# Input projections as three products of rounded parts, with the residual kept in DRAM

## The diff under test

Each weight tile and each activation tile is split into a part rounded to fp32r ("high", a ScalarE copy) and the remainder ("low", a VectorE subtraction), and each exact float32 product becomes three fp32r products: high by high, low by high, high by low. The weights' high halves go to three buffers of 512 columns (two of them over `sums`), the remainders replace the weights in the ring. The activations' high parts are written over the residual `xT`, the remainders over `hT`. So the residual is kept in DRAM: copied there at the start, loaded back after the last input projection, and stored again after the output stage of each layer, which ends with a wait for these stores. The first projection runs its two products with the high activations ahead of the gates, and the third after them. The ring is loaded two projections ahead.

```diff
--- before.py
+++ after.py
@@ -82,7 +82,7 @@
 
 
     rest = iter(range(NPROJ))
-    plan = [("norm",), ("proj", next(rest)), ("gates",), ("ada", 0)]
+    plan = [("norm",), ("first_high",), ("gates",), ("proj", next(rest)), ("ada", 0)]
 
     def fill(n=1):
         plan.extend(("proj", next(rest)) for _ in range(n))
@@ -123,7 +123,7 @@
     spread, ada = [], iter(range(1, ADA_LAYER))
     for n, st in enumerate(plan):
         spread.append(st)
-        if n >= 3 and st[0] in ("proj", "l2sum", "l2row", "prep", "decay") and not ("u", 1, 0) in spread:
+        if n >= 4 and st[0] in ("proj", "l2sum", "l2row", "prep", "decay") and not ("u", 1, 0) in spread:
             t = next(ada, None)
             if t is not None:
                 spread.append(("ada", t))
@@ -161,7 +161,7 @@
     return sum(1 for t in range(i) if on_dve(t) == dve)
 
 
-def first_block(nc, stream, cols, gates_w, lru_w, mk, bf, xT, sums, CST, cond_in, ada_in, mod):
+def first_block(nc, stream, cols, gates_w, lru_w, mk, bf, xT, xT_at, xs, xs_in, sums, sums_at, CST, cond_in, ada_in, mod):
     ctx = ExitStack()
     with ctx:
         def sb(name, shape, dt=F32):
@@ -183,6 +183,7 @@
         mixed = sb("mixed", [P, NMIX, S])
         lat = sb("lat", [P, QL + KVL, S])
         kpe = sb("kpe", [P, S])
+        ring_at = nc.sbuf_base
         ring = sb("ring", [P, RING, SLOT])
         col = sb("col", [P, NCOL])
         wgate = sb("wgate", [P, KD, 8])
@@ -233,6 +234,11 @@
         high_q = over("mixed_high_heads", [P, MH, S], arena_at)
         high = [high_h[:, t, :] if t < 4 else high_q[:, t - 4, :] if t < 12 else high_h[:, t - 8, :] for t in range(NMIX)]
         wsplit = over("wsplit", [P, 2, 2, SLOT], arena_at + 8 * 512 * 4)
+        ring_low = over("ring_low", [P, RING, SLOT], ring_at)
+        x_high = over("x_high", [P, KD, S], xT_at)
+        x_low = high_h
+        half_high = [sb("half_high", [P, SLOT // 2], F32R)[:]] + [
+            over(f"half_high{n}", [P, SLOT // 2], sums_at + n * SLOT * 2)[:] for n in range(2)]
 
         sm = sb("sm", [P, 512])
 
@@ -268,7 +274,7 @@
             "l2_row l2_done prep_mm prep_v first_mm inv_v u_mm u_sb x_mm wn_mm wn_sb vn_mm vn_sb state_mm "
             "state_v osq_a osum_v opow_p on_v ot_mm gdn_done cond_in cond_a ada_v ada_out lat_sq lat_sum lat_sqrt lat_rec lat_row lat_done "
             "lru_mm lru_sig lru_a lru_v rope_mm rope_v s_mm max_v exp_a soft2_v t_mm pt_v pt_a pv_mm mla_done out_mm x_done "
-            "slot_used high_p low_p w_high w_low").split()}
+            "slot_used high_p low_p w_high w_low half_mm hi_w lo_w h_high h_low x_back x_out").split()}
         w_ready = [sem(f"w_ready{r}") for r in range(RING)]
         ada_ready = [sem(f"ada_ready{r}") for r in range(2)]
         allsems = list(s.values()) + w_ready + ada_ready
@@ -337,15 +343,27 @@
                                       ada_in[bass.ds(layer * ADA_LAYER + t, 1)].rearrange("a p n -> p (a n)")
                                       ).then_inc(ada_ready[t % 2], 16)
 
-                    at_slot = 0
+                    at_slot = 2
+                    load_slot(0)
+                    load_slot(1)
                     for st in PLAN:
                         if st[0] == "ada":
                             load_ada(st[1])
-                        elif st[0] == "proj" and SLOT_AT[st] == at_slot:
+                        elif st[0] == "proj" and st[1] + 2 == at_slot and at_slot < NPROJ:
                             load_slot(at_slot)
                             at_slot += 1
                     for j in range(at_slot, NSLOT):
+                        if j == NPROJ + RING - 1:
+                            sp_.wait_ge(s["proj_mm"], NPROJ)
+                            sp_.wait_ge(xs_in, 16)
+                            sp_.dma_start(xT[:].rearrange("p k n -> p (k n)"), xs[bass.ds(layer, 1)].rearrange("a p n -> p (a n)")
+                                          ).then_inc(s["x_back"], 16)
                         load_slot(j)
+                    for k in range(0, KD, 2):
+                        sp_.wait_ge(s["x_done"], k + 2)
+                        sp_.dma_start(xs[bass.ds(layer + 1, 1)].rearrange("a p n -> p (a n)")[:, k * S:(k + 2) * S],
+                                      xT[:, k:k + 2, :].rearrange("p k n -> p (k n)")).then_inc(s["x_out"], 16)
+                    sp_.wait_ge(s["x_out"], 16 * (KD // 2))
 
 
                 @block.tensor
@@ -385,18 +403,38 @@
                                           wgate[:, k, :], start=(k == 0), stop=(k == KD - 1))
                         last.then_inc(s["gates_mm"], 1)
 
+                    def weight_high(i, k):
+
+                        return half_high[(2 * i + k // 4) % 3][:, (k % 4) * P:(k % 4 + 1) * P]
+
+                    def high_products(i, k):
+                        if k % 4 == 0:
+                            pe.wait_ge(s["lo_w"], 2 * i + k // 4 + 1)
+                        b = bank[i % 2][:]
+                        ins = mm(b, weight_high(i, k), x_high[:, k, :], start=(k == 0), stop=False)
+                        if k == 0:
+                            release(ins)
+                        mm(b, ring_low[:, i % RING, k * P:(k + 1) * P], x_high[:, k, :], start=False, stop=False)
+
+                    def first_high():
+                        for k in range(KD):
+                            pe.wait_ge(s["h_high"], k + 1)
+                            high_products(0, k)
+
                     def proj(i):
                         b = bank[i % 2]
                         if i >= 2:
                             proj_emptied(pe, i - 2)
                         if i < NPROJ:
-                            w = slot(SLOT_AT[("proj", i)])
                             for k in range(KD):
+                                wh = weight_high(i, k)
                                 if i == 0:
-                                    pe.wait_ge(s["h_ready"], k + 1)
-                                last = mm(b[:], w[:, k * P:(k + 1) * P], hT[:, k, :], start=(k == 0), stop=(k == KD - 1))
-                                if k == 0:
-                                    release(last)
+                                    pe.wait_ge(s["h_low"], k + 1)
+                                else:
+                                    high_products(i, k)
+                                last = mm(b[:], wh, x_low[:, k, :], start=False, stop=(k == KD - 1))
+                                if k == 3:
+                                    last.then_inc(s["half_mm"], 1)
                             used = True
                         elif i < UK0:
                             t = i - UQ0
@@ -658,7 +696,8 @@
                                 last = mm(bank[o % 2][:], wl[:, c], mh, start=False, stop=(half == 1 and k == 7))
                             last.then_inc(s["out_mm"], 1)
 
-                    do = {"norm": norm, "gates": gates, "proj": proj, "decay": decay, "l2sum": l2sum, "l2row": l2row,
+                    do = {"norm": norm, "first_high": first_high, "gates": gates, "proj": proj, "decay": decay,
+                          "l2sum": l2sum, "l2row": l2row,
                           "prep": prep, "first": first, "u": u, "x": x_, "wn": wn, "value": value, "state": state,
                           "gdnout": gdnout, "latsum": latsum, "latrow": latrow, "lrugate": lrugate, "rope": rope}
                     for name, *args in PLAN:
@@ -682,6 +721,21 @@
                     def norm():
                         act.wait_ge(s["norm_sum"], 1)
                         af(hs, bank[7][:, 0:4], ACT.Sqrt, bias=epsc, scale=1.0 / D).then_inc(s["norm_sqrt"], 1)
+                        weights_high(0)
+                        for k in range(KD):
+                            act.wait_ge(s["h_ready"], k + 1)
+                            af(x_high[:, k, :], hT[:, k, :], ACT.Copy).then_inc(s["h_high"], 1)
+
+                    def weights_high(i):
+
+                        act.wait_ge(w_ready[i % RING], 16 * (i // RING + 1))
+                        for half in range(2):
+                            n = 2 * i + half
+                            if half == 0 and i >= 2:
+                                act.wait_ge(s["proj_mm"], i - 1)
+                            if half == 1 and i >= 1:
+                                act.wait_ge(s["half_mm"], i)
+                            af(half_high[n % 3], ring[:, i % RING, half * 512:half * 512 + 512], ACT.Copy).then_inc(s["hi_w"], 1)
 
                     def gates():
 
@@ -712,6 +766,8 @@
 
                     def proj(i):
                         b = bank[i % 2]
+                        if i + 1 < NPROJ:
+                            weights_high(i + 1)
                         if i < GZ0:
                             act.wait_ge(s["conv_step"], 4 * (i + 1))
                             h = i % 4
@@ -887,6 +943,20 @@
                         for k in range(KD):
```

(24 more changed lines are left out.)

## The computation

```python
D_MODEL, SEQ, DEPTH = 1024, 512, 2
# first_block, for each of its two layers l, in outline
h = rmsnorm(x, norm_gain[l])          # 512 x 1024
p = h @ w_in[l]                       # 512 x 4808: q, k, v, 8 gates, gate z, latents, rope key, z, lru x, lru z
...
x = x + mixed @ w_out[l]              # mixed is 512 x 2048
```

## Where the time went without the edit

| what | value |
|---|---|
| time, median of 3 runs | 2818.56 us (2816.64 to 2826.01) |
| the profiled execution | time 2823.97 us, span 2822.1 us |
| granted TensorE clock, mean | 0.943 |
| TensorE matmul | 2601.9 us busy, 92% |
| TensorE weight load | 1629.7 us, 58% |
| VectorE | 1284.6 us, 46% |
| ScalarE | 943.2 us, 33% |
| GpSimd | 341.9 us, 12% |
| DMA | 394.23 MB, mean 140 GB/s |

### One profiled run, no edit

How to read it: one execution, slowest core, us unless ns; L and a number is a source line. 1 busy time by engine, 2 the same in 40 slices (tenths; PEclk the granted TensorE clock), 3 DMA queues, 4 the chain that set the end, 5 groups by cost and what they waited for, 6 DMA issues and landing times. The chain is left out here.

```text
span 2822.1 us, 30139 instructions
## 1 busy us (share of the span) xinstructions
PE 2601.9 (92%) x10110; PEld 1629.7 (58%) x10110; DVE 1284.6 (46%) x2141; ACT 943.2 (33%) x1515; POOL 341.9 (12%) x352
## 2 busy tenths in 40 slices
PE   6798999999679999999969998996899999999978
PEld 3456754458445675444745444354566667676657
DVE  4564212453365431045342227423766666666633
ACT  3201223323220112233230205101166666666630
POOL 0000000220000000021000000000133333333420
PEclk9799999999789999999979998896999999999989
DMA  3240112102133101120221210012589999999955
GB/s 140 110 152 31 38 45 75 60 16 75 70 112 134 60 31 52 60 75 1 90 99 52 67 45 0 0 38 83 215 319 356 360 353 346 359 359 354 367 196 194
DMA packets 83092, 394.23 MB, mean 140 GB/s; under 512 B 18480, under 2 KB 18608, under 8 KB 64688
## 3 DMA queue, kind: packets, MB, share of 16 engines
q1 hardware_dynamic: 63120, 359.29, 34.2%
q0 software_dynamic: 19872, 33.60, 3.1%
HBM read 391.77 MB, written 39.85 MB: 153 GB/s over the span
## 5 line engine op out<-in xcount | busy, mean ns | idle before, releaser
L397 PE MATMUL bank<-hT,ring 128*128 128x512 f32 x1216 | 550.8, 610 | 7.4 <-DMA ring<-in_stream 5.2
L397 PEld LDWEIGHTS bank<-hT,ring 128*128 128x128 f32 x1216 | 234.7, 197 | 288.7 <-issue 286.6
L2424 DVE TENSOR_TENSOR weights_low<-expert_weights,weights_high 128x1024 fp32r<-128x1024 f32 x272 | 327.6, 1225 | 159.2 <-ACT weights_high L2176 158.9
L2176 ACT ACTIVATE weights_high<-expert_weights 128x1024 fp32r<-128x1024 f32 x272 | 288.1, 1060 | 125.8 <-PE ps L2087 104.1
L2108 PE MATMUL ps<-expert_weights,gT 128*128 128x512 f32 x544 | 246.1, 595 | 1.5 <-ACT gT L2192 1.5
L2085 PE MATMUL ps<-weights_high,xb_parts 128*128 128x512 f32 x544 | 243.2, 447 | 3.1 <-DVE xb_parts L2430 3.1
L2086 PE MATMUL ps<-weights_low,xb_parts 128*128 128x512 f32 x544 | 216.2, 397 | 0.0
L2087 PE MATMUL ps<-weights_high,xb_parts 128*128 128x512 f32 x544 | 216.2, 397 | 0.0
L2254 POOL COPY toki<-tok_all 128x1 int32 (+1 forms) x70 | 82.0, 1172 | 677.3 <-DVE tok_all L2419 672.2
L2108 PEld LDWEIGHTS ps<-expert_weights,gT 128*128 128x128 f32 x544 | 98.1, 190 | 100.2 <-issue 98.4
L1448 PE MATMUL ps<-hT,ring 128*128 128x512 f32 (+1 forms) x352 | 133.2, 536 | 0.0
(11 more groups left out here) (464 smaller groups left out, 3981.9 us busy)
## 6 DMA issues: line engine op xcount, KB each, us to landing
expert_weights<-in_expert_up SPq DMA_DIRECT2D x68, 2048.0 KB, 11.6
ring<-in_stream SPq DMA_DIRECT2D x160, 512.0 KB, 3.5
expert_weights<-in_expert_down SPq DMA_DIRECT2D x68, 1024.0 KB, 7.0
lat<-in_ada SPq DMA_DIRECT2D x48, 512.0 KB, 3.8
expert_weights<-expert_rows SPq DMA_DIRECT2D x8, 2048.0 KB, 20.0
expert_weights<-in_stream SPq DMA_DIRECT2D x6, 512.0 KB, 6.8
arena<-in_const SPq DMA_DIRECT2D x1, 2432.0 KB, 14.1
xT<-in_x SPq DMA_DIRECT2D x2, 1024.0 KB, 6.1
```

The costliest lines, as they stand in the source:

```text
L397: last = mm(b[:], w[:, k * P:(k + 1) * P], hT[:, k, :], start=(k == 0), stop=(k == KD - 1))
L2176: af(hup[:, cols], wup[:, u % UN, cols], ACT.Copy).then_inc(s["hup_a"], 1)
L2424: v.tensor_tensor(lup[:, u % UN, cols], wup[:, u % UN, cols], hup[:, cols], ALU.subtract).then_inc(s["lup_v"], 1)
```

## Measured

The kernel now needs 1.6% less time.

The kernel takes 2775.6 us (median of 4 runs, 2768.57 to 2780.14) against 2817.6 us before in the same comparison: ratio 0.9841, 95% interval 0.9815 to 0.9866, or 42 us less. The profiled execution took 2777.74 us, its span is 2775.9 us and its mean granted clock 0.934 (0.943 before). The forecast was 2774 us.

What follows compares the result with a forecast made beforehand. TensorE was taken as the bound for most of the time in the input projections. The sum -105 + 46 + 6 + 3 = -50 us gave 2769 us, and 5 us for filler made 2774 us, range 2735 to 2812.

Steps and rivals of the forecast that it cites:

- 105 us off TensorE: All 76 input projections: three rounded products cost 0.69 us against 0.85 us for an exact one, 105 us less on TensorE.
- 22 us of them hidden by VectorE in the layers' early parts: Early in each layer: saving of four projections forgone (6 us), another 5 us lost over the next eight.
- 24 us up to the first l2 sums: Each layer up to its first l2 sums: 12 us lost to VectorE's added remainders and TensorE stalls.
- 6 us at the start: Kernel start: saving the residual from DRAM to DRAM ahead of the masks delays it by some 6 us.
- 3 us for the last stores: End of each layer: waiting for the last store adds 1.5 us a layer.
- 5 us for shorter filler: Inverse: shorter filler between its dependent steps may expose some 5 us more.
- The saving of the first four projections: Early in each layer: the saving of four projections was counted as forgone, 6 us.
- the second tile's: Early in each layer: the second tile's remainders stand behind the gates' small steps in VectorE's order, so TensorE stalls.
- The reload is hidden: After the last projection: the residual's reload hides behind the latent projections, at no cost.
- The slow side: Weight tiles split only as buffers free, behind VectorE queues: 1.5 us on 76 projections, 114 us, about 2888 us; slower: 0.09.

## Looking back

### Why the prediction was right, and which of its terms were mis-sized

The kernel took 2775.6 us where 2774 us was forecast. The forecast's sum was: 105 us off TensorE, 22 us of them hidden by VectorE in the layers' early parts, 33 us of new waits (24 us up to the first l2 sums, 6 us at the start, 3 us for the last stores), 5 us for shorter filler.

- **The main cause: the products are cheaper.** One exact float32 product of 128x128 by 128x512 costs 0.86 us at full clock (two records, 0.43 us apart), three fp32r products 0.69 us, and TensorE bounds most of a layer. Shown: with one float32 product of the high parts in place of the three in 74 of the 76 projections, and everything else of the change kept, the kernel took 2855.2 us. The form of the product is thus worth 79.6 us, and the rest costs 37.6 us against the 2817.6 us of before: 79.6 - 37.6 = 42 us, the measured gain. The Trainium skill, "FP8 and Floating Point Precision", section "TensorE Precision Notes", has true FP32 as four passes through the array; the trace agrees in so far as 0.86 us are 3.7 times the 0.231 us between fp32r products.
- **Mis-sized: 105 us off TensorE.** The form of the product alone, in those 74 projections, took 2608.8 - 2512.4 = 96.4 us off its busy time (with the float32 product, and with the three); between the kernel before and the changed one it fell by 89.5 us. The price at full clock was right; the forecast applied it as if the clock stayed as it was. The mean granted clock fell from 0.943 to 0.934, which with two levels, full and half, is 2 x 0.057 x 2822 = 322 us at half before and 2 x 0.066 x 2776 = 366 us after. An fp32r product at half takes 0.427 us in place of 0.231 us, so 44 us more of it cost at most 44 x 0.46 = 20 us. By the distances between starts less of it fell on these products: 105 of the changed kernel's stand at the lower clock (105 x 0.196 = 21 us) and 31 of the kernel before (31 x 0.424 = 13 us), 8 us more.
- **Right in kind, mis-sized and partly misplaced: part of the saving is hidden where VectorE sets the pace.** From the gates to the first l2 sums of layer 1 VectorE is busy 44.61 of 49.18 us. Of the 96.4 us, 79.6 us reach the time: 17 us do not, where 22 had been counted as hidden. Those 22 us were put into the layers' early parts, from the first matmul to the prep steps. There TensorE is 33.7 us less busy with three products than with one, and 26.0 us of them are gained: 8 us hidden. The saving of the first four projections had been given up whole, but 8.7 us of it arrive, 7.8 us in layer 1 (2.8 us of these by a clock that happened to be lower) and 0.9 us in layer 2. The forecast did not see another such place: between the delta rule's prep steps VectorE is busy 40.90 of 41.44 us, and 2.6 us of the 5.3 us that the price gives are gained in each layer. Without the third product of each tile nothing was gained there, and 1.79 us a projection behind them.
- **Mis-sized: new work and waits, 33 us counted, 37.6 us measured.** Against the kernel before, the two layers up to the first l2 sums are 37.3 us longer with the float32 product kept, where 24 us had been counted; the start adds 5.2 us, and later stretches give 5.6 us back. With the three products they are 13.3 and 15.3 us longer. In layer 1 this is TensorE's waits: 25.8 us, before 12.2 us. Without VectorE's subtractions for the weight remainders the kernel took 2741.2 us, 34 us less, 19 us of it up to the first l2 sums. Not all waits are theirs: TensorE waits 10.50 us for the fourth tile of a layer, which the profile puts down to VectorE's remainders, and without them it still waited 8.98 us, for the high halves that ScalarE makes behind its part of the decay. The forecast gave ScalarE no term, as it has room: busy 177 of the first 735 us before, yet its order holds this tile back. What moving these copies ahead of the decay is worth was not tested.
- **Missed: the place of the first tile's remainders.** The forecast named the second tile's, which stand behind the gates' small steps (a 3.81 us wait). The first tile's two subtractions, 1.28 us, stand behind all eight steps that write the activations, and TensorE waits 6.23 us for its first product. With these two alone moved ahead of the eight steps the kernel took 2755.3 us, 20 us less. 9 us of that are seen up to the decay of the two layers, nearly all in layer 2; the rest goes with a mean clock of 0.938 in place of 0.934, which was not isolated.
- **Right in part: the copy of the residual delays the start.** It was put at 6 us; the first matmul starts 5.45 us later, and at 14.75 us again with the copy behind the masks. Whether that is worth anything at the end stays open: that one execution took 2777.9 us.
- **Right: the reload is hidden, and the layer's end costs little.** Latent projections and attention of layer 1 take 149.02 us, before 149.20 us; its output stage and end take 2.6 us more, where 1.5 us had been counted.
- **Wrong and small: shorter filler in the inverse exposing 5 us.** The stretch of the inverse, with six projections, fell from 108.50 to 100.82 us, 1.28 us a projection, nearly the whole difference in price (8 x 0.165 = 1.32 us).
- **The slow side did not come.** A wait of 1.5 us on each of 76 projections would be 114 us; the products that open a projection waited 45.4 us in all, 32.9 us of it put down to weight remainders.

So the total came out within 2 us by luck, because its errors offset each other: 9 us too much off TensorE (105 for 96.4) and 5 us too little for new work, against 5 us too much hidden and 5 us for filler that cost nothing. What was right is the mechanism and the order of its sizes.

### What to carry to other kernels

Price a matmul form by the distance between its starts, not by its record's length: fp32r records of 0.39 us stood 0.23 us apart, and so three of them beat one exact product. Then find which stretches the receiving engine paces, since the cheaper product earned its full 1.3 us a projection only where TensorE was the bound. When work is added to an engine that takes its instructions in order, put it where that engine idles ahead of its next input: 1.28 us of subtractions in the wrong place held the first product back by 4.8 us in layer 1, and moving them won 20 us of the kernel. Look at the order of lightly loaded engines too: with no remainders to wait for, TensorE still waited 9 us for a tile's copies on ScalarE, which is busy 34.2 of the 83.3 us up to the first l2 sums.

### What the hardware showed that was not expected

- An fp32r product of 512 columns starts 0.427 us after the last at the lower clock and 0.231 us at the full one, not half of 0.427. The Trainium skill, "TensorE: Matmul & The Clock Gate", section "Wait — 56ns, not 53.3ns?", has 426.7 and 215.7 ns for 512 columns; the trace agrees at the lower level and is 15 ns above at the full one, in a stream where each product has a weight load of its own (189 to 200 ns).
- The clock can enlarge a saved wait or take it back. With the start 5.5 us earlier one execution was no shorter in the end; with the first remainders moved, layer 1 won 4.1 us and gave 3.2 us back at a lower clock, and layer 2 won 5.3 us and 3.2 us more. The lower level follows the waits early in a layer: in the first stretch of layer 2 TensorE is busy 52.51 of 86.86 us and the granted clock is 0.66 (51.93 of 71.59 us and 0.74 before). The whole program moves with it: the kernel after's four executions took 2768.6 us at a mean clock of 0.937 and 2780.1 us at 0.933.
